# Expert down weights streamed by output channels, the quarters combined slab by slab, and the first embedding-gate slab in two halves

**Profile.** One profiled execution on the slowest core, in us unless ns is written; L12 is line 12 of the kernel. 1 busy time (PEld: TensorE's weight loads), 2 busy tenths in 40 slices (PEclk: granted clock), 3 DMA queues, 4 the chain that ended last, 5 costly groups with the idle time before them and its releaser, 6 DMA issues. The chain is left out here.

```text
span 1980.4 us, 21134 instructions
## 1 busy us (share of the span) xinstructions
PE 1702.6 (86%) x9146; PEld 1114.5 (56%) x9146; DVE 548.5 (28%) x1131; ACT 343.9 (17%) x734; POOL 0.2 (0%) x4
## 2 busy tenths in 40 slices
PE   9999985676666999999665766589999999999999
PEld 8788631132222877884121222168888877888744
DVE  4853210010000676431000000036565433210000
ACT  2241200000000323311000000012341434110000
POOL 0000000000000000000000000000000000000000
PEclk9999998888888999999887888899999999999999
DMA  8446899999999744489999999983343433334341
GB/s 360 164 170 281 344 428 427 429 426 428 427 427 428 316 165 170 163 319 428 428 428 428 425 428 428 427 355 142 116 147 135 141 113 113 125 131 165 133 170 64
DMA packets 40609, 561.45 MB, mean 284 GB/s; under 512 B 4640, under 2 KB 4896, under 8 KB 6048
## 3 DMA queue, kind: packets, MB, share of 16 engines
q1 hardware_dynamic: 40512, 560.04, 69.7%
HBM read 558.97 MB, written 1.05 MB: 283 GB/s over the span
## 5 line engine op out<-in xcount | busy, mean ns | idle before, releaser
L1741 PE MATMUL ps<-late,ring 128*128 128x256 f32 (+1 forms) x1312 | 288.4, 381 | 0.0
L1741 PEld LDWEIGHTS ps<-late,ring 128*128 128x128 f32 (+1 forms) x1312 | 245.9, 188 | 40.7 <-issue 3.3
L611 PE MATMUL ps<-late,ring 128*128 128x256 f32 x1088 | 239.5, 380 | 0.0
L1296 PE MATMUL ps<-l_extra,hB 128*32 128x512 f32 x1024 | 158.9, 749 | 90.4 <-DMA l_extra<-in_stream 88.6
L611 PEld LDWEIGHTS ps<-late,ring 128*128 128x128 f32 x1088 | 205.6, 190 | 31.1 <-issue 3.7
L1296 PE MATMUL ps<-ring,hB 128*32 128x512 f32 x1024 | 139.2, 672 | 70.7 <-DMA ring<-in_stream 70.7
L1296 PEld LDWEIGHTS ps<-l_extra,hB 128*32 128x32 f32 x1024 | 33.8, 124 | 195.0 <-issue 116.6
L1296 PEld LDWEIGHTS ps<-ring,hB 128*32 128x32 f32 x1024 | 31.8, 116 | 158.3 <-issue 119.0
L2008 PE MATMUL ps<-ring 128*128 128x512 f32 x256 | 110.0, 592 | 0.0
L1054 DVE SCALAR_TENSOR_TENSOR l_extra<-l_extra,lpar 128x256 f32<-128x256 f32 x232 | 102.1, 482 | 3.6
L1308 PE MATMUL ps<-ring,hB 128*32 128x512 f32 x512 | 69.4, 667 | 36.9 <-DMA ring<-in_stream 36.9
(11 more groups left out here) (337 smaller groups left out, 1725.7 us busy)
## 6 DMA issues: line engine op xcount, KB each, us to landing
ring<-in_stream SPq DMA_DIRECT2D x156, 2048.0 KB, 36.1
l_extra<-in_stream SPq DMA_DIRECT2D x80, 2048.0 KB, 49.0
late<-in_stream SPq DMA_DIRECT2D x16, 2048.0 KB, 49.3
ring<-in_stream SPq DMA_DIRECT2D x6, 1792.0 KB, 21.1
ring<-in_stream SPq DMA_DIRECT2D x4, 1344.0 KB, 8.0
ring<-in_stream SPq DMA_DIRECT2D x2, 1764.0 KB, 9.6
l_extra<-in_stream SPq DMA_DIRECT2D x2, 1280.0 KB, 48.3
ring<-in_stream SPq DMA_DIRECT2D x2, 1024.0 KB, 8.0
```

The source lines that it names most:

```text
L611: mm = self.nc.tensor.matmul(out[:, m * T:(m + 1) * T], w[:, k, c * P:(c + 1) * P], src[:, k, :], start=(k == 0), stop=(k == kc - 1))
L1296: mm = nc.tensor.matmul(out[js, :], x_slots[:, c, js], w[:, 0, j * D + at:j * D + at + FF], start=(c == 0), stop=(c == DC - 1))
L1741: mm = nc.tensor.matmul(out[0:width, m * T:(m + 1) * T], w[:, k, (c0 + m) * width:(c0 + m + 1) * width], src[:, k, :], start=(k == 0), sto ...
```

**Old kernel.**

| | before |
|---|---|
| median of 3 runs | 1982.85 us (1982.50 to 1983.29) |
| the profiled execution: its own time / its span | 1982.21 / 1980.4 us |
| TensorE busy | 1702.6 us, 86% of the span |
| mean granted TensorE clock | 0.946 of full |
| data read from memory | 558.97 MB |
| 250 to 600 us, experts of layer 0: TensorE busy / clock / DMA share | 233.07 us / 0.88 / 1.01 |
| 700 to 860 us, front of layer 1: TensorE busy / clock / DMA share | 159.17 us / 1.00 / 0.48 |
| 1360 to 1980 us, second block: TensorE busy / clock / DMA share | 614.26 us / 1.00 / 0.38 |

**Task.**

```python
h = x + mixer(norm(x))                             # attention and convolution
x2 = h + sum over each token's 2 experts of gate * (silu(z @ w_gate[e]) * (z @ w_up[e])) @ w_down[e]
x3 = x2 + (p @ w_ple_proj) * sigmoid(norm_ple(x2) @ w_ple_gate)
```

**Change tried.** The down weights of a quad are cut by output channels instead of hidden channels: each of the four slabs holds all 512 hidden channels and a quarter (256) of the output channels. A slab so gives finished sums of one quarter, with 16 products 256 wide instead of 8 products 512 wide. Each quarter is copied, combined and added to `xT` behind its own slab, in the same quad. In a layer's last quad its gains are applied then too. `y_slots` shrinks to two quarters and lies over `hid_slots`. The scaled input of the embedding gate moves from `hA`, which lies in one of the stream's buffers, to `work`. The first slab of the embedding gate is laid out in two halves of output channels and sent as two DMAs, each with a signal of its own. A path that is entered only where an expert has more tokens than slots reads the new layout (not shown).

```diff
-QUAD_SLABS = DC + FC
+PIECES = 4
+PIECE = D // PIECES
+QUAD_SLABS = DC + PIECES
...
         gu = gu.reshape(QUADS, QUAD, DC, P, 2 * FF).transpose(0, 2, 3, 1, 4)
-        dn = np.asarray(a["w_exp_down"][l]).reshape(QUADS, QUAD, FC, P, D).transpose(0, 2, 3, 1, 4)
+        gu = gu.reshape(QUADS, DC, P, SLAB)
+        dn = np.asarray(a["w_exp_down"][l]).reshape(QUADS, QUAD, FC, P, PIECES, PIECE).transpose(0, 4, 3, 1, 2, 5).reshape(QUADS, PIECES, P, SLAB)
         both = np.concatenate([gu, dn], axis=1).reshape(QUADS * QUAD_SLABS, P, SLAB)
         slabs.extend(both)
         put(np.concatenate([chunked(np.asarray(a["w_ple_proj"][l])).reshape(P, -1), columns_of_rows(np.asarray(a["p"][l, 0]))], axis=1))
-        cols(np.asarray(a["w_ple_gate"][l]), 0, count=2)
+        for c0 in (0, BANK):
+            gate = np.asarray(a["w_ple_gate"][l])[:, c0:c0 + BANK]
+            put(chunked(gate).reshape(P, DC, 2, BANK // 2).transpose(0, 2, 1, 3))
...
+        self.halved = [0] + [self.slabs.first[l, "ple_gate"] for l in range(DEPTH)]
...
-            n = chunks * cols // 2 if i == 0 else 0
-            if i == 0:
-                sp.dma_start(self.slot(s)[0:rows, 0:n], self.stream[0, 0:rows, 0:n]).then_inc(self.opened, 16)
+            n = chunks * cols // 2 if i in self.halved else 0
+            if n:
+                sp.dma_start(self.slot(s)[0:rows, 0:n], self.stream[self.slabs.at[i], 0:rows, 0:n]).then_inc(self.opened, 16)
             sp.dma_start(self.slot(s)[0:rows, n:chunks * cols], self.stream[self.slabs.at[i], 0:rows, n:chunks * cols]).then_inc(self.landed[s], 16)
...
-        self.hg = dict(ple=self.hA, mix=self.hB, ffn=self.hA)
+        self.hg = dict(ple=work[:, 0:2048].rearrange(three, c=DC), mix=self.hB, ffn=self.hA)
...
-        self.y_slots = flat_b[:, DC * P:2 * DC * P]
-        self.hid_slots = self.y_slots[:, 0:FF]
-        self.hidT = self.y_slots[:, FF:2 * FF].rearrange(three, c=FC)
+        self.y_slots = flat_b[:, DC * T - 2 * PIECE:]
+        self.hid_slots = flat_b[:, DC * T - FF:]
+        self.hidT = flat_b[:, DC * P:DC * P + FC * P].rearrange(three, c=FC)
...
     def ple_tensor(self, pe, claim, layer):
         first, store = self.store.slabs.first, self.store
         i = first[layer, "ple_gate"]
-        w = store.wait(pe, i)
-        self.fill_bank(pe, claim, "ple_gate", 0, w, 0, self.hA, DC, self.scaled["ple"])
+
+        def halves(i):
+            return flat(store.view(i)).rearrange("p (h k n) -> p h k n", h=2, k=DC)
+
+        w = halves(i)
+        pe.wait_ge(store.opened, 16 * (store.halved.index(i) + 1))
+        self.fill_bank(pe, claim, "ple_gate", 0, w[:, 0], 0, self.hg["ple"], DC, self.scaled["ple"])
         self.mean_square(pe, claim, "ple")
-        self.fill_bank(pe, claim, "ple_gate", 1, w, 1, self.hA, DC)
+        store.wait(pe, i)
+        self.fill_bank(pe, claim, "ple_gate", 1, w[:, 1], 0, self.hg["ple"], DC)
         store.free(i, self.filled["ple_gate"], 2)
-        w = store.wait(pe, i + 1)
-        self.fill_bank(pe, claim, "ple_gate", 2, w, 0, self.hA, DC)
+        store.wait(pe, i + 1)
+        w = halves(i + 1)
+        self.fill_bank(pe, claim, "ple_gate", 2, w[:, 0], 0, self.hg["ple"], DC)
         for m in range(2):
             out = claim("ple_gate", 3 + m)
             for k in range(DC):
-                mm = self.nc.tensor.matmul(out[:, 0:T], w[:, k, (2 + m) * P:(3 + m) * P], self.hA[:, k, :],
+                mm = self.nc.tensor.matmul(out[:, 0:T], w[:, 1, k, m * P:(m + 1) * P], self.hg["ple"][:, k, :],
                                            start=(k == 0), stop=(k == DC - 1))
             mm.then_inc(self.filled["ple_gate"], 1)
         store.free(i + 1, self.filled["ple_gate"], 5)
...
+            if b == 2:
+                act.wait_ge(self.slab_used, (QUADS - SPLIT) * QUAD_SLABS)
...
     def ple_vector(self, dve, step, layer, then_norm):
         vec = self.nc.vector
-        added = 4 * (QUADS - SPLIT - 1)
-        for b in range(5):
-            if b < 4:
-                self.add_part(dve, added + b)
-            if b:
-                dve.wait_ge(self.part_added, added + b)
-                self.scale_by_gain(layer, "ple", range(2 * b - 2, 2 * b))
...
-        def combine(n):
-            pe.wait_ge(self.put_copied, n + 1)
-            pe.wait_ge(self.y_left, n + 1)
-            for b in range(4):
-                if b == 2:
-                    pe.wait_ge(self.y_right, n + 1)
-                k = 4 * n + b
-                if k >= 2:
-                    pe.wait_ge(self.part_added, k - 1)
-                for m in range(2):
-                    c = 2 * b + m
-                    mm = nc.tensor.matmul(part_banks[b % 2][:, m * T:(m + 1) * T], y_slots[:, c * P:(c + 1) * P], put,
-                                          start=True, stop=True)
-                mm.then_inc(self.part_filled, 1)
+        def combine(n, r):
+            k = 4 * n + r
+            if r == 0:
+                pe.wait_ge(self.put_copied, n + 1)
+            pe.wait_ge((self.y_left, self.y_right)[r % 2], k // 2 + 1)
+            if k >= 2:
+                pe.wait_ge(self.part_added, k - 1)
+            for m in range(2):
+                at = r % 2 * PIECE + m * P
+                mm = nc.tensor.matmul(part_banks[r % 2][:, m * T:(m + 1) * T], y_slots[:, at:at + P], put, start=True, stop=True)
+            mm.then_inc(self.part_filled, 1)
...
-        def down(q, n, f):
-            i = store.slabs.expert(layer, q * QUAD_SLABS + DC + f)
+        def down(q, n, r):
+            i = store.slabs.expert(layer, q * QUAD_SLABS + DC + r)
             w = store.wait(pe, i)
-            for half in range(2):
+            if 4 * n + r >= 2:
+                pe.wait_ge((self.y_left, self.y_right)[r % 2], 2 * n + r // 2)
+            for f in range(FC):
                 for j in range(QUAD):
                     js = slice(SLOTS * j, SLOTS * (j + 1))
-                    if f == FC - 1 and half == 1 and j == 0:
-                        mm.then_inc(self.y_half, 1)
-                    mm = nc.tensor.matmul(y_banks[half][js, :], hidT[:, f, js], w[:, 0, j * D + half * BANK:j * D + (half + 1) * BANK],
-                                          start=(f == 0), stop=(f == FC - 1))
+                    at = (j * FC + f) * PIECE
+                    mm = nc.tensor.matmul(y_banks[r % 2][js, 0:PIECE], hidT[:, f, js], w[:, 0, at:at + PIECE], start=(f == 0), stop=(f == FC - 1))
             mm.then_inc(self.slab_used, 1)
-            store.free(i, self.slab_used, n * QUAD_SLABS + DC + f + 1)
+            store.free(i, self.slab_used, n * QUAD_SLABS + DC + r + 1)
...
-                if c == 0 and q > q0:
-                    combine(n - 1)
...
             pe.wait_ge(self.hidT_ready, n + 1)
-            if n:
-                pe.wait_ge(self.y_left, n)
-                pe.wait_ge(self.y_right, n)
-            for f in range(FC):
-                down(q, n, f)
-                if q == QUADS - 1 and f < FC - 1:
-                    if f == 1:
-                        pe.wait_ge(self.put_copied, n + 1)
-                    self.fill_bank(pe, claim, "ple", f + 1, w, f + 1, pT, PLE // P)
-                    if f == FC - 2:
+            for r in range(PIECES):
+                down(q, n, r)
+                if q == QUADS - 1 and r < PIECES - 1:
+                    self.fill_bank(pe, claim, "ple", r + 1, w, r + 1, pT, PLE // P)
+                    if r == PIECES - 2:
                         store.free(i, self.filled["ple"], 4)
-        combine(n)
+                combine(n, r)
...
-            act.wait_ge(self.y_half, n + 1)
-            if n:
-                act.wait_ge(self.part_filled, 4 * n)
-            nc.scalar.copy(self.y_slots[:, 0:BANK], ps[2][:]).then_inc(self.y_left, 1)
-
-    def moe_vector(self, dve, q0, q1, n0):
+            for r in (0, 2):
+                act.wait_ge(self.slab_used, n * QUAD_SLABS + DC + r + 1)
+                if 4 * n + r >= 2:
+                    act.wait_ge(self.part_filled, 4 * n + r - 1)
+                nc.scalar.copy(self.y_slots[:, 0:PIECE], ps[2][:, 0:PIECE]).then_inc(self.y_left, 1)
...
-            if q > q0:
-                for b in range(4):
-                    self.add_part(dve, 4 * (n - 1) + b)
             if q < q1 - 1:
                 self.choose(dve, q + 1, n + 1)
             dve.wait_ge(self.gu_silu, n + 1)
             vec.tensor_tensor(self.hid_slots, ps[1][:], self.hid_slots, ALU.mult).then_inc(self.hid_ready, 1)
-            dve.wait_ge(self.slab_used, (n + 1) * QUAD_SLABS)
-            vec.tensor_copy(self.y_slots[:, BANK:], ps[3][:]).then_inc(self.y_right, 1)
-        if q1 < QUADS:
-            for b in range(4):
-                self.add_part(dve, 4 * n + b)
+            for r in range(PIECES):
+                k = 4 * n + r
+                if r % 2:
+                    dve.wait_ge(self.slab_used, n * QUAD_SLABS + DC + r + 1)
+                    if k >= 2:
+                        dve.wait_ge(self.part_filled, k - 1)
```

(35 more changed lines are left out.)

**After the run.** The kernel needs nearly the same time, 0.19% less.

| | before | changed |
|---|---|---|
| median | 1982.15 us (18 runs, 1980.29 to 1985.21) | 1977.97 us (18 runs, 1976.20 to 1979.16) |
| ratio to before, 95% interval | | 0.9981 (0.9975 to 0.9987) |
| the profiled execution: its own time / its span | 1982.21 / 1980.4 us | 1978.83 / 1977.0 us |
| TensorE busy / mean granted clock | 1702.6 us / 0.946 | 1713.4 us / 0.945 |
| 240 to 640 us, experts of layer 0: TensorE busy / stream | 269.18 us / 427 GB/s | 274.94 us / 427 GB/s |

What follows compares the result with a forecast made beforehand. The weight stream was taken to bound the expert stage, leaving the stretch from last slab to gate in each layer. Gains of 1.3 + 2.2 = 3.5 us, less about 0.4 for weight loads, gave 1979.7 us, range 1978.2 to 1982.3.

Steps and rivals of the forecast that it cites:

- moving the earlier quads' combining buys nothing: Expert stage: the weight stream sets the time, so moving the combining of all earlier quads buys nothing by itself.
- the first half of the gate's slab comes in time, and a whole slab would hold the gate back: Embedding gate's start: first half lands about 2.4 us behind the last expert slab, in time; a whole one delays the gate.
- The length of the new stretch: Last expert slab to gate's first product, each layer: 3.4 us instead of 5.66, so 2.2 us less.
- Less about 0.4 for twice as many weight loads: Whole kernel: twice as many weight loads take about 0.4 us off the 3.5 us gain, leaving 3.1 us.
- The 0.9 us by which layer 0's last down products would start late: Layer 0's last quad: low-clock first group, 3.62 us, puts TensorE at 643.3, 0.9 later than the last slab; layer 1 spared.
- The sum: Whole kernel: gains of 1.3 + 2.2 = 3.5 us, less about 0.4, give 3.1 us, 1979.7 us.
- The strongest way to slower: Expert quarters: narrow products take 3.6 us a slab instead of 1.9, kernel about 1992.5 us; slower by over 0.2%: 0.07.

Runs made afterwards that it cites:

- the second profile: The changed kernel as it is, run again on one chip beside the one with the gate slab whole: 1977.39 us against 1980.90 before, ratio 0.9982.

**Why the prediction was right, and which of its terms missed.**

**The main cause.** What the change brings is the stretch from the start of the last expert slab's down products to the first product of the embedding gate: 3.45 us instead of 5.66 us, in both layers, 4.4 us together, against 4.18 us measured (1977.97 us against 1982.15, ratio 0.9981, 0.9975 to 0.9987, which is 2.6 to 5.0 us). It was 3.45 us in all four stretches that were profiled of the changed kernel. With only the last quad of each layer in the new order it was 3.45 us too, and the kernel 0.9984 of before (0.9975 to 0.9993). With the new order in all quads but the last it was 5.66 us, and the ratio 1.0003 (0.9994 to 1.0012).

**That moving the earlier quads' combining buys nothing** held. The stream ran at 427 GB/s with it and without, and the extra TensorE time (239.96 us busy from 250 to 600 us instead of 233.07) went into waits for slabs. The runs bound what it could bring or cost at about 1.8 us.

**That the first half of the gate's slab comes in time, and a whole slab would hold the gate back,** held. The half was forecast about 2.4 us behind the last expert slab and landed 2.5 us behind it, and the gate's first product waited for no transfer. What the forecast didn't say is that neither part of the change gives a measurable gain alone: the halves without the new order gave 1.0001 (0.9992 to 1.0010), the new order with a whole gate slab 1.0002 (0.9993 to 1.0011) and, on another chip, 1.0000 (0.9991 to 1.0009). Together they gave 0.9982 (0.9973 to 0.9991) on that chip. Before, combining ended when the whole slab was there anyway; with only one quarter left to combine, the slab became the next limit, 4.9 us behind the last expert slab. The stretch alone would leave the whole slab a gain of 2 x (5.66 - 4.9) = 1.5 us. None was measured, though the intervals reach to 0.9991. In one of four gates a clock that fell behind the wait took 1.7 us; whether that accounts for the rest is open.

**The length of the new stretch** was forecast as 3.4 us and was 3.45: 1.93 of down products, 0.55 of waiting for the copy of a quarter, and 0.97 from the start of combining to the gate's first product.

**"Less about 0.4 for twice as many weight loads"** is the term that missed. It was worked out from no row. Thirty-two loads and products 256 wide took 1.93 us, sixteen of each 512 wide 1.92. The weight loads of the changed kernel's group of 32 take 1.45 us and lie under its products. The Trainium skill, "TensorEngine Tiling (Array Packing)", Key Properties, says that separate tiles of the array can load weights and multiply in parallel; by that rule the loads into one group of 32 columns hide under the products of another, and this trace agrees (1.45 us of loads in 1.93 us of products).

**The 0.9 us by which layer 0's last down products would start late** was put as certain in layer 0 and as absent in layer 1; it is neither. The mechanism is real. In a layer's last quad a quarter takes TensorE 4.65 us (4.6 forecast; 633.96 to 638.61 to 643.26 us in one execution) and a slab comes every 4.9 us. So of the 1.7 us that the first quarter loses at the low clock, 1.0 is left at the last one. But whether the first quarter meets the low clock changes from one execution to the next. Its down products took 1.93 us in both layers of the changed kernel's first profile, where the last ones waited for their slab. They took 2.41 us, with 3.16 us of embedding products behind them, in layer 0 of the second profile, where the last ones started 1.0 us after their slab had landed. Of the five profiles with the new order in the last quad this happened in three in layer 0, and in one of these in layer 1 too. The forecast had spared layer 1 because its slabs came 15.98 us apart from first to last in the one trace of before; in the changed kernel the first and last down products there start 1308.11 - 1293.47 = 14.64 us apart.

**The sum.** The forecast of 1979.7 us took 3.1 us off 1982.85 us, a ratio of 0.9984; the ratio came out as 0.9981 (0.9975 to 0.9987). The median of 1977.97 us lies just below the forecast range of 1978.2 to 1982.3 us, and before measured 1982.15 us in that comparison, 0.7 us less than the forecast started from. Between the profiled execution of before and the first one of the changed kernel, layer 0 gained 1.32 us, as forecast (1.3), but by luck: there the last slab itself came 0.9 us later, not TensorE. Layer 1 gained 2.1, and the whole 3.4. So the 0.4 us is shown to be nothing. The late start, 1.0 us in four of ten profiled stretches, averages 0.8 us a kernel, near the 0.9 forecast; 4.4 - 0.8 = 3.6 us lies within the measured 2.6 to 5.0, and so does the forecast 3.1.

**The strongest way to slower**, products with twice the loads at 3.6 us a slab, did not occur: 3.6 us was seen only at the low clock. Its price was also summed too high for its own terms. Three quarters of 6.3 us and a last one of 3.6 + 0.65 + 0.9 us, without embedding products, put the gate 3.8 and 2.4 us later than before, not 5.5 and 4.2: the kernel would end at about 1989 us instead of 1992.5.

**What to carry to other kernels.**

Where a stream of weights sets the time, look at what is left to do once the last piece of it has landed. Cutting the last weights by output instead of by the summed dimension lets all but one piece be finished before the end, and only the last group of weights of each layer had to be cut so. Then look at what limits next: here it was the next slab's arrival, and neither part of the change, the new cut or the halved next slab, gave a measurable gain without the other.

**What the runs showed of the hardware that was not expected.**

In the kernel with the new order and the gate's first slab sent whole, TensorE waited 1.29 us for that slab in layer 1, behind a stretch in which it had already waited 0.55 us for a copy. About 3 us at 1.2 GHz followed and cost 1.7 us more. The same wait of 1.27 us in layer 0 of that execution was followed by full clock. The Trainium skill, "TensorE: Matmul & The Clock Gate", HAM oscillation — how this bites in real kernels, describes a kernel whose waits of about 3 to 5 us for a DMA between short groups of products bring the clock down; this trace shows such a fall behind one wait of 1.29 us and none behind the other.

That the wait caused the fall isn't shown, as the clock also fell where TensorE had hardly waited. In the second block, from 1540 to 1575 us, TensorE was busy 34.6 to 34.9 of 35 us in all eight profiled executions. The mean granted clock was 0.95 there in six of them and 1.00 in two. The same 32 products, in the kernel before and in the second execution of the changed one:

```profile
1562.42 8.84 PE L1741 MATMUL ps<-late,ring 128*128 128x256 f32 x32
```

```profile
1558.37 7.15 PE L1743 MATMUL ps<-late,ring 128*128 128x256 f32 x32
```

The fall takes 1.7 us. It is most of what lies between the spans of the two executions of the changed kernel, 1977.0 and 1974.7 us.

The start of layer 1's experts differs in the same way. The mean granted clock from 860 to 900 us was 0.96 before, 1.00 in the changed kernel's execution with a span of 1974.7 us, and 0.91 in the one with the whole gate slab and a span of 1983.4 us. That last one took up layer 1's last slab at 1311.22 us instead of 1307.48, 3.74 us later, of which 1.01 us was there at layer 0's gate. So single spans are poor evidence for a change of 0.2%. The stretch from the last slab's use to the gate's first product repeated to 0.02 us in the changed kernel and to 0.02 us in that of before.
